# Step inputs loaded across block borders, constants loaded in the first block, the initial sample state loaded early, and the final state stored without a wait, in an RWKV recurrence

### What does this kernel compute?

```python
def wkv7_scan(r, w, k, v, kk, a, s0, reverse):
    def step(s, inp):
        r_t, w_t, k_t, v_t, kk_t, a_t = inp
        sa = jnp.einsum('bhvk,bhk->bhv', s, -kk_t)
        s = s * w_t[:, :, None, :] + sa[..., None] * (kk_t * a_t)[:, :, None, :] + v_t[..., None] * k_t[:, :, None, :]
        return s, jnp.einsum('bhvk,bhk->bhv', s, r_t)
    xs = tuple(jnp.moveaxis(t, 1, 0) for t in (r, w, k, v, kk, a))
    s_fin, y = lax.scan(step, s0, xs, reverse=reverse)
    return jnp.moveaxis(y, 0, 1), s_fin
...
        y_prompt, s_a, s_b, s_c = layer(l, y_prompt, c_ctx[None, :], z_a, z_b, z_c)
...
        y_sample, _, _, _ = layer(l, y_sample, c, state_rwkv[:, l], state_rglru[:, l], state_ssd[:, l])
```

### Which lines change?

The tiles `feat` and `rt` and the semaphores of the slots move out of the blocks into one tile `inputs`, which lives through all three blocks, and the loads are numbered through all 18 steps. The last two steps of a block issue the inputs of the first two steps of the next one; as inside a block, each load waits for all products of the step that used the slot. The unnamed block is gone: its four constant loads and the zeroing of the state are in `rc`, with the inputs of step 0 between the identity and the masks. After the inputs of step 1 come two new loads of the initial sample state into a tile `s0`. In `sw` both states are turned one after the other into two banks, VectorE copies the new one, and the wait for the store of the final state stands at the end of `ry`. `mixer_outputs` puts its tile `pick` into the memory of `inputs`.

```diff
-        self.pick = s.sb("pick", [NJ_A * NT * 2, NJ_A * NT, P])
+        self.pick = spare[0:NJ_A * NT * 2, 0:NJ_A * NT * P].rearrange("p (t k) -> p t k", k=P)
...
+        inputs = s.sb("inputs", [P, 2, 5, 2, 4, RC])
+        slot_in = [s.sem(f"slot_in{i}") for i in range(2)]
+        sio, s0 = s.sb("sio", [P, 2, 4, HD]), s.sb("s0", [P, 2, 4, HD])
...
-                    for n in range(2):
-                        load(n)
+                    if tag == "rc":
+                        for hs in halves:
+                            sp.dma_start(ident[hs, :], d["ident"][0:HD, 0:HD]).then_inc(const_in, 16)
+                        load(0)
+                        sp.dma_start(masks[:], d["rw_masks"]).then_inc(const_in, 16)
+                        sp.dma_start(pc[:].rearrange("p r j c -> p (r j c)"), d["PC"]).then_inc(const_in, 16)
+                        load(1)
+                        for h, hs in enumerate(halves):
+                            sp.dma_start(s0[hs].rearrange("p g c t -> p (g c) t"), ext(d["rw_s0"], h)).then_inc(s0_in, 16)
                     side = aside([other.sync(sp) for other in others])
                     for n in range(n_chunks):
                         for _ in range(NP_):
                             for other in side:
                                 other.turn()
-                        if n + 2 < n_chunks:
+                        if base + n + 2 < len(plan):
                             for g in range(2):
                                 sp.wait_ge(product[g], NP_ * (n + 1))
-                            load(n + 2)
+                            load(base + n + 2)
...
                 @block.tensor
                 def _(pe):
+                    pe.wait_ge(const_in, 64)
+                    pe.wait_ge(zeroed, 1)
...
+                    if tag == "ry":
+                        act.wait_ge(moved, 32)
...
             @block.tensor
             def _(pe):
-                def turn_all(src):
-                    for c in range(8):
-                        for hs in halves:
-                            last = pe.matmul(turn[hs, c * HD:(c + 1) * HD], src[hs, c // 4, c % 4, :], ident[hs, :], start=True, stop=True)
-                    last.then_inc(turned, 1)
-                turn_all(S)
-                pe.wait_ge(copied, 1)
-                pe.wait_ge(fin_in, 32)
-                turn_all(sio)
+                pe.wait_ge(s0_in, 32)
+                for dst, src in ((turn, S), (start, s0)):
+                    for c in range(8):
+                        for hs in halves:
+                            last = pe.matmul(dst[hs, c * HD:(c + 1) * HD], src[hs, c // 4, c % 4, :], ident[hs, :], start=True, stop=True)
+                    last.then_inc(turned, 1)
+
+            @block.vector
+            def _(dve):
+                dve.wait_ge(turned, 2)
+                dve.tensor_copy(flat(S), start[:])
...
-                act.wait_ge(moved, 32)
-                for h, hs in enumerate(halves):
-                    act.dma_start(sio[hs].rearrange("p g c t -> p (g c) t"), ext(d["rw_s0"], h)).then_inc(fin_in, 16)
-                act.wait_ge(turned, 2)
-                act.activation(flat(S), turn[:], ACT.Copy).then_inc(copied, 1)
```

More of the change, by code:

```diff
@@ L1554, with __init__ @@
     PIECES = SPREAD + WIDE + 5
-    def __init__(self, nc, d, stack):
+    def __init__(self, nc, d, stack, spare):
         self.d = d
@@ L1609, in gpsimd @@
         pool.wait_ge(self.par_in, 48)
-        pool.tensor_copy(self.pick[:].rearrange("p t (h k) -> p (t h) k", h=2), self.ident[0:n, 0:n].unsqueeze(2).broadcast_to([n, n, HD])
+        pool.tensor_copy(self.pick.rearrange("p t (h k) -> p (t h) k", h=2), self.ident[0:n, 0:n].unsqueeze(2).broadcast_to([n, n, HD])
                          ).then_inc(self.pick_made, 1)
@@ L1706, in vector, with mixer_outputs @@
             yield
-def mixer_outputs(nc, d, keep):
+def mixer_outputs(nc, d, keep, spare):
     NX, NB, NCH, HC, GW = SSD_NX, SSD_NB, SSD_NCH, SSD_HC, SSD_GW
@@ L1731, in mixer_outputs @@
         pool_n = s.sem("pool_n")
-        other = RwkvOutput(nc, d, stack)
+        other = RwkvOutput(nc, d, stack, spare)
         block = stack.enter_context(nc.Block())
@@ L1972, in recurrences @@
         Stmp = s.sb("Stmp", [P, 2, 4, HD])
-        sio = s.sb("sio", [P, 2, 4, HD])
+        inputs = s.sb("inputs", [P, 2, 5, 2, 4, RC])
+        slot_in = [s.sem(f"slot_in{i}") for i in range(2)]
+        sio, s0 = s.sb("sio", [P, 2, 4, HD]), s.sb("s0", [P, 2, 4, HD])
+        ext = lambda ap, h: ap[:, h::2].rearrange("r j v k -> v (r j) k")
         halves = (slice(0, HD), slice(HD, P))
-        const_in, zeroed = s.sem("const_in"), s.sem("zeroed")
+        const_in, zeroed, s0_in, moved = (s.sem(n) for n in ("const_in", "zeroed", "s0_in", "moved"))
         W_MASK = {"W2": 0, "W4": 1, "W8": 2, "W16": 3, "W32": 4}
@@ L1978, in recurrences, with chunk_of, run @@
         rep = lambda ap, n=4: ap.unsqueeze(1).broadcast_to([P, n, ap.shape[-1]])
-        def run(tag, chunk0, total, first_step, n_chunks, BANKS, beside):
+        plan = [(0, TC // RC, i) for i in range(TC // RC)] + [(TC // RC, TS // RC, i) for i in range(TS // RC)]
+        def chunk_of(g, m):
+            chunk0, total, step = plan[m]
+            return chunk0 + step if g == 0 else chunk0 + total - 1 - step
+        def run(tag, base, n_chunks, BANKS, beside):
             with ExitStack() as inner:
                 q = Scope(nc, inner, tag)
-                feat = q.sb("feat", [P, 2, 4, 2, 4, RC])
-                rt = q.sb("rt", [P, 2, 2, 4, RC])
                 names = "X1 Y1 Tt Bt bT kT vT W X Y R U"
@@ L1990, in run @@
                 bank = [[q.ps(f"bank{g}{i}") for i in range(BANKS)] for g in range(2)]
-                slot_in = [q.sem(f"slot_in{i}") for i in range(2)]
                 product = [q.sem(f"product{g}") for g in range(2)]
@@ L2012, in chunk, with load @@
                 def chunk(g, n):
-                    step = first_step + n
-                    return chunk0 + step if g == 0 else chunk0 + total - 1 - step
+                    return chunk_of(g, base + n)
                 @block.sync
                 def _(sp):
-                    def load(n):
-                        slot = n % 2
+                    def load(m):
+                        slot = m % 2
                         for g in range(2):
-                            t0 = slice(chunk(g, n) * RC, (chunk(g, n) + 1) * RC)
+                            t0 = slice(chunk_of(g, m) * RC, (chunk_of(g, m) + 1) * RC)
                             for ar in range(4):
-                                sp.dma_start(feat[:, slot, ar, g], d["RW"][ar, g].rearrange("(j p) t -> p j t", p=P)[:, :, t0]
+                                sp.dma_start(inputs[:, slot, ar, g], d["RW"][ar, g].rearrange("(j p) t -> p j t", p=P)[:, :, t0]
                                              ).then_inc(slot_in[slot], 16)
-                            sp.dma_start(rt[:, slot, g], d["RT"][g].rearrange("(j p) t -> p j t", p=P)[:, :, t0]
+                            sp.dma_start(inputs[:, slot, 4, g], d["RT"][g].rearrange("(j p) t -> p j t", p=P)[:, :, t0]
                                          ).then_inc(slot_in[slot], 16)
-                    for n in range(2):
-                        load(n)
+                    if tag == "rc":
[7 more added lines that the diff above has]
+                            sp.dma_start(s0[hs].rearrange("p g c t -> p (g c) t"), ext(d["rw_s0"], h)).then_inc(s0_in, 16)
                     side = aside([other.sync(sp) for other in others])
@@ L2042, in _ @@
                 def _(pe):
+                    pe.wait_ge(const_in, 64)
+                    pe.wait_ge(zeroed, 1)
                     side = aside([other.tensor(pe) for other in others])
                     def step(n):
-                        slot = n % 2
-                        pe.wait_ge(slot_in[slot], 16 * 10 * (n // 2 + 1))
+                        slot = (base + n) % 2
+                        pe.wait_ge(slot_in[slot], 16 * 10 * ((base + n) // 2 + 1))
                         for k, (name, _, deps) in enumerate(PRODUCTS):
@@ L2060, in step @@
                                 B = lambda nm, c, h: buf[nm][halves[h], g, c, :]
-                                I = lambda ar, c, h: feat[halves[h], slot, ar, g, c, :]
+                                I = lambda ar, c, h: inputs[halves[h], slot, ar, g, c, :]
                                 KKT, BH, KH, V = range(4)
@@ L2072, in step @@
                                 for c in range(4):
-                                    r = lambda h: rt[halves[h], slot, g, c, :]
+                                    r = lambda h: inputs[halves[h], slot, 4, g, c, :]
                                     eye = lambda h: ident[halves[h], :]
@@ L2153, in _ @@
                     side = aside([other.gpsimd(pool) for other in others])
+                    pool.wait_ge(const_in, 64)
                     def step(n):
@@ L2172, in _ @@
                 def _(dve):
```

(23 more changed lines are left out.)

### What did one profiled run look like?

The page is one execution under the profiler, slowest core; times in us unless marked ns, Lnnn a source line. Parts: engine busy times, 40 slices in busy tenths (PEclk is TensorE's granted clock), DMA queues, the critical chain, the costliest instruction groups (busy, mean ns, idle before and its releaser), DMA issues. The chain is left out here.

```text
span 4744.9 us, 90345 instructions
## 1 busy us (share of the span) xinstructions
PE 4112.4 (87%) x39565; PEld 3433.4 (72%) x39565; DVE 2558.3 (54%) x3168; ACT 1869.7 (39%) x2320; POOL 408.6 (9%) x395
## 2 busy tenths in 40 slices
PE   4499999999975898799966999539999999999993
PEld 0499999999965566688855877527777777777772
DVE  2500045444446455465575556476676666667675
ACT  0211133333332544333343444215555555555555
POOL 0300011111110111101000000000010001001100
PEclk7699999999987999899977999669999999999996
DMA  8622233333335766433146465618889888888886
GB/s 320 217 70 65 70 102 110 115 111 110 111 96 148 238 219 231 111 93 97 55 159 242 141 239 183 216 62 288 297 293 302 299 286 296 304 287 301 297 288 254
DMA packets 599111, 915.74 MB, mean 193 GB/s; under 512 B 156898, under 2 KB 366462, under 8 KB 574638
## 3 DMA queue, kind: packets, MB, share of 16 engines
q1 hardware_dynamic: 559276, 831.24, 51.6%
q0 software_dynamic: 9216, 37.75, 3.2%
q10 hardware_dynamic: 30228, 40.98, 2.7%
HBM read 772.16 MB, written 137.68 MB: 192 GB/s over the span
## 5 line engine op out<-in xcount | busy, mean ns | idle before, releaser
L3017 DVE TENSOR_TENSOR ex_lo<-moe_raw,ex_hi 128x2048 fp32r<-128x2048 f32 x384 | 879.9, 2292 | 414.4 <-ACT ex_hi L2963 414.3
L2963 ACT ACTIVATE ex_hi<-moe_raw 128x2048 fp32r<-128x2048 f32 x384 | 735.9, 1917 | 608.8 <-PE ex_bank L2905 386.9
L794 PE MATMUL feat_acc<-proj_hH,feat_wH 128*128 128x384 f32 x2112 | 717.5, 340 | 17.9 <-DVE feat_wL L763 10.4
L794 PE MATMUL feat_acc<-proj_hH,feat_wL 128*128 128x384 f32 x2112 | 708.0, 335 | 0.0
L794 PE MATMUL feat_acc<-proj_hL,feat_wH 128*128 128x384 f32 x2112 | 708.0, 335 | 0.0
L763 DVE TENSOR_TENSOR feat_wL<-proj_raw,feat_wH 128x1024 fp32r<-128x1024 f32 (+1 forms) x88 | 106.7, 1214 | 578.4 <-ACT feat_wH L731 578.3
L794 PEld LDWEIGHTS feat_acc<-proj_hH,feat_wH 128*128 128x128 f32 x2112 | 397.8, 188 | 24.0 <-DVE feat_wL L763 10.8
L794 PEld LDWEIGHTS feat_acc<-proj_hL,feat_wH 128*128 128x128 f32 x2112 | 397.9, 188 | 0.0
L794 PEld LDWEIGHTS feat_acc<-proj_hH,feat_wL 128*128 128x128 f32 x2112 | 397.8, 188 | 0.0
L2905 PE MATMUL ex_bank<-ex_hi,ex_xH 128*128 128x512 f32 x1024 | 328.0, 402 | 13.3 <-DVE ex_lo L3017 11.8
L731 ACT ACTIVATE feat_wH<-proj_raw 128x1024 fp32r<-128x1024 f32 (+1 forms) x88 | 91.8, 1044 | 612.7 <-PE feat_acc L794 610.5
(11 more groups left out here) (489 smaller groups left out, 6819.5 us busy)
## 6 DMA issues: line engine op xcount, KB each, us to landing
moe_raw<-in_w_gate SPq DMA_DIRECT2D x256, 512.0 KB, 7.0
moe_raw<-in_w_up SPq DMA_DIRECT2D x256, 512.0 KB, 9.3
moe_raw<-in_w_down SPq DMA_DIRECT2D x256, 512.0 KB, 7.0
md_slab<-in_w_mod SPq DMA_DIRECT2D x64, 1024.0 KB, 5.9
op_wr<-in_w_out SPq DMA_DIRECT2D x96, 512.0 KB, 5.4
proj_raw<-in_w_in SPq DMA_DIRECT2D x86, 512.0 KB, 3.7
mod_slab<-in_w_mod SPq DMA_DIRECT2D x8, 4096.0 KB, 30.9
scratch_FEAT<-feat_out ACTq DMA_DIRECT2D x43, 576.0 KB
```

Of the source, the lines that this page charges most:

```text
L794: last = pe.matmul(acc[n % 2][:, g, 0:SEG], a[:, part, t, :], b[:, k, cols], start=k == 0 and j == 0, stop=k == KT - 1 and j == 2)
L2963: act.activation(hi[:, n % NS], raw[:, n % NRAW], ACT.Copy).then_inc(hi_made, 1)
L3017: dve.tensor_tensor(lo[:, n % NS], raw[:, n % NRAW], hi[:, n % NS], ALU.subtract).then_inc(lo_made, 1)
```

### How fast was the old version?

| what | before |
|---|---|
| median of three runs | 4745.49 us |
| the profiled execution, its time | 4746.69 us |
| its span | 4744.9 us |
| TensorE matmul busy, share of the span | 4112.4 us, 87% |
| 1371 to 1388 us (constants, start of `rc`): TensorE busy, granted clock | 0.00 us, 0.55 |
| 1388 to 1491 us (`rc`) | 68.04 us, 0.84 |
| 1491 to 1507 us (`sw` and its borders) | 3.12 us, 0.64 |
| 1507 to 1534 us (start of `rs`) | 6.79 us, 0.56 |
| 1534 to 1934 us (rest of `rs`) | 352.29 us, 0.95 |
| 1934 to 1950 us (border, start of `ry`) | 1.84 us, 0.56 |

### What happened to the run time?

New time over old: 0.9963, so close to no change.

The changed kernel takes 4725.88 us, the median of six runs (4716.45 to 4735.49); six runs of the kernel before gave 4747.56 us (4743.0 to 4750.07). The ratio is 0.9963, with a 95% interval of 0.9948 to 0.9978: 10.4 to 24.7 us faster. A second set of four runs of the same changed kernel had a median of 4728.08 us, beside 4747.03 us for sixteen runs of the kernel before: 19.0 us, a ratio of 0.9950 (0.9933 to 0.9967).

The account below looks back on a forecast made before the run. At the borders of three blocks no engine was held to be the limit, only waits for transfers, their issue on SyncE, or block ends. Terms -2.5 + 5.5 - 8 - 11.5 - 5.5 = -22 us gave 4723.5 us, between 4714 and 4733.

Parts of the forecast that it names:

- The end of the context block: Context block's end: ten loads of the fourth step come behind SyncE's last stores, a loss of 5.5 us.
- The state swap: Swap between context and seven-step blocks: without an awaited store and load about 4 us remain, a gain of 8.
- The start of the seven-step block: First step of `rs`: the RG-LRU's own loads gate it and come 12 us earlier, a gain of 11.5.
- The border between the two sample blocks: From modulation's last stores to first SSD load: ten of twenty load issues move ahead, a gain of 5.5 us.
- The start of the context block: First constant load to first product: one border and the constants' wait go, SyncE is shared; gain 2.5 us.
- All else should stay: Everything outside the five places at the block borders was to keep its time.
- The strongest way to a slower kernel: Last two steps of blocks: early loads block SyncE, three waits of some 10 us, about 4757 us; slower given 0.03.

### Why was the prediction right in its total, and wrong in two of its terms?

**The main cause: waiting for transfers and their issue at the block borders is gone.** From the zeroing of the state to the first step of the last block the changed kernel takes 572.6 and 572.9 us in two traces, the kernel before 588.5 and 591.6. With only the state swap changed the kernel took 4740.92 us, and with only the step loads carried over the borders 4735.64, against 4747.03 for the kernel before beside them: 6.1 us (interval 1 to 14) and 11.4 (7 to 19). The same stretch was 583.3 us with the swap alone and 579.9 with the loads alone. The whole change took 4725.88 against 4747.56, 21.7 us, and in a second set 4728.08 against 4747.03, 19.0 us. Below, two numbers for a term are those of the first and of the second pair of traces of the two kernels.

**The end of the context block, where ten step loads now come behind the last stores, was to lose 5.5 us: 6.1 and 4.8 lost.** Right, for the reason given. SyncE's program has the ten loads behind its neighbour's last stores and behind the wait for them to land, so the block can't end before they are issued, which took 5.3 us (1494.88 to 1500.22). The first product of the swap came 9.6 and 9.1 us after the last state update instead of 3.5 and 4.3. With only the loads carried over it came 5.2 us later than in the first trace of before. The second ten of the loads that left the next block are issued between the two context steps (1445.70 to 1452.91); with the loads alone the stretch from the first convolution to the last state update took 91.8 us, against 91.9 and 92.8 before, so they cost nothing there.

**The state swap, rid of its awaited store and load, was to gain 8: 7.3 and 8.5 gained.** Right. It had a store awaited, then a load awaited: the reload was issued 1.95 us after the store's issue had ended (1497.78 to 1499.73), and its products came 2.4 us after its own issue. Now it takes 3.7 and 3.4 us from its first product to the start of its last copy instead of 11.0 and 11.9. The Trainium skill, "DMA: Bandwidth & Descriptors", section "Anatomy of one DMA — SWDGE (gpsimd) path", puts a fixed cost of about 2.0 us on a transfer issued by GpSimd, most of it the wait for completion; the 1.95 and 2.4 us here, of transfers issued by ScalarE, agree in size.

**The start of the seven-step block (`rs`) was to gain 11.5: 8.6 and 9.1 gained. This is the term that was mis-sized most.** The prediction held that the RG-LRU's loads gate the first step, and that they come 12 us earlier. They did (11.85 us, measured from the swap's last copy). What it took for granted is that all behind them would move with them. From the first of these loads to the convolution passed 10.7 us instead of 7.5, and the rows show three causes. The issue of the identity took 1.44 us instead of 0.43; why stays open. VectorE's first operation on the RG-LRU took 1.29 us instead of 0.17, now beside a clearing by GpSimd that used to be over by then. And the convolution then stood 1.2 us for its input: SyncE waits for GpSimd to clear the padding before it loads it, and GpSimd clears after its first additions, which follow the first products, so that load was issued at 1513.77 though SyncE was free at 1509.97. In the kernel before the load followed the identity's issue within 0.3 us, since the clearing was done by then. With the clearing moved to the front, the last two causes went and the path from the swap's last copy to the third masked product (VectorE's first operation behind that convolution) was 1.6 to 2.0 us shorter; then ScalarE's three activations with their table loads ended last.

**The border between the two sample blocks, with ten of twenty loads behind it gone to its front, was to gain 5.5: 5.9 and 6.0 gained.** Right; also 5.7 with the step loads alone.

**The start of the context block, without its block of constants, was to gain 2.5: 1.0 and 1.1 gained.** A second, smaller miss. Products now wait for the masks and the decay factors, which are issued behind the first step's inputs and ended last (the wait is put down to the decay factors), so the first product came 12.7 us after the first constant load instead of 14.2. The prediction counted the two new state loads as a cost; they show none, for with the swap alone they are there and the first convolution comes 24.2 us after the zeroing, as in the kernel before (24.2 and 24.8). SyncE waits there too for GpSimd's clearing, and in both kernels the convolution's inputs are issued 0.3 us after it ends. With the block of constants put back, the first convolution came 1.0 to 1.5 us later after the zeroing than in the changed kernel. The rest of the context block was 1.2 and 0.2 us longer and the rest of the seven-step block 0.4 shorter and 1.0 longer; two traces of one kernel differ there by up to 0.9 us, so neither is shown to be an effect of the change. The parts sum to 15.9 and 18.7 us, where 22 was forecast.

**"All else should stay": on the average it may have, in a single trace it did not.** In the first pair of traces the nine-step block (`ry`) and the mixer were 13.8 us shorter, the stages behind them 5.5 longer and those ahead of the change 1.3 longer, so that the span was 22.8 us shorter. Nothing shows that the 13.8 us are a gain of the change. The kernel before, run again unchanged, was itself 9.6 us shorter there than in its first trace, the changed kernel 6.9 longer. The sixth step of `ry` is 43.6 to 43.8 us at a granted clock of 1.00 or 48.3 to 48.6 at 0.89, and with only the swap changed, the code of `ry` being that of before but for one wait at its end, it was 43.6. So the median's gain of 21.7 us lies closer to the forecast of 22 than its terms do, and that closeness is partly luck: the interval of the ratio (10.4 to 24.7 us) holds the 15.6 to 19.0 us of the traces and holds 22 as well, and the second set of the same kernel gained 19.0. Whether shorter borders also leave the clock high a little more often stays open: the sixth step was long in both traces of before and short in both of the changed kernel, but long in two of the four variants, and eight traces can't settle it.

The strongest way to a slower kernel, that the loads ahead of a border stall SyncE's program inside the last steps, did not show: from the third masked product of its first step to its last state update the seven-step block took 401.6 and 402.5 us, against 401.9 and 401.5.

### What carries over to other kernels?

Loads moved ahead of a border are paid there if the queue that issues them first waits for something else to land: here 11 to 12 us of issue went from behind each border and 5.3 of it came to stand ahead, and only the difference is a gain. The other half is issued a step earlier, beside running products, and showed no cost here. When a wait is removed, look for what it had hidden, and follow the next two chains to their ends before crediting the whole of it: here loads that came 12 us earlier gave 9. And where single stages can run at one of two clocks, take a second trace of both kernels before a difference of some us in an untouched stage is given a cause.

### What did the runs show of the hardware?

TensorE's clock didn't fall every time the engine did the same thing. In the sixth and seventh step of `ry` TensorE stands twice for issue, 5.2 to 5.6 us in sum in each of the six traces read for it (before 5.6 and 5.3, after 5.4 and 5.2, the swap alone 5.3, the constants back 5.2), and the sixth step then ran at a mean granted clock of 1.00 or of 0.89, with 4.5 to 5.0 us between the two. In the first trace of the kernel before the long step is at 1.00 but for one stretch of 10.2 us at 0.50 (2215.8 to 2226.0), half of which is about the difference. The mixer's stretch came out at 134.2 to 134.3 us (clock 0.81 to 0.82) or at 138.6 to 139.4 (0.74 to 0.75), with two traces between them. By the Trainium skill, "TensorE: Matmul & The Clock Gate", section "What's actually happening", the gate gives the half or the full rate and nothing between, and when it changes depends also on how the work falls against a count that runs on its own; a mean of 0.89 is then a step with a part of it at 1.2 GHz, and two executions of the same work may differ. The traces agree with both, by that stretch at 0.50 and by the swap's first turn: its 32 products took 1.15 us in one trace of the kernel before, where the clock fell as they ended (1495.6), and 1.97 in the other, where it had fallen 1.1 us ahead of them (1496.8, first product 1497.92). The count itself shows in no trace here.

The spread in total time is as large as the effect studied. Ten runs of the kernel before, unchanged, went from 4735.89 us (granted clock 0.926 over the span) to 4758.81 (0.922), while its first six lay within 4743.0 to 4750.07. How much of the spread the clock makes was not tested.
